# Modulation weights multiplied in the branch stages, and squares added by VectorE before TensorE sums them

## What was changed

The 48 products (`ada`) leave the up stage of half 0 and stand in the three branch stages, two before each of the 8 merges. The matmuls that sum `mod` over the partitions leave the third norm pair for the second. For four norms of half 0 (mem, z1, z2, z3) VectorE adds squared blocks 1 to 6 onto block 0 as they come, and TensorE sums two blocks (0 and 7) in place of eight, after all eight squares are ready. In half 1 nothing changes.

```diff
-        ... ("ss3", 2), ("up", 32), ("down", 8), ("ss5", 1), ("mod_cols", 1), ("ss6", 1), ("mod_rows", 8),
+        ... ("ss3", 1), ("mod_cols", 1), ("ss4", 1), ("mod_rows", 8), ("up", 32), ("down", 8), ("ss5", 1), ("ss6", 1),
+ADDED = {key: n + 1 for n, key in enumerate(((0, "mem"), (0, "z1"), (0, "z2"), (0, "z3")))}
...
# TensorE
+            def sums_of_added(hf, name):
+                b = bank()
+                for k in (0, KB - 1):
+                    pe.wait_ge(S["sq_ready"], SQUARES[hf][name] + KB)
+                    if k == 0:
+                        pe.wait_ge(S["sq_added"], ADDED[hf, name])
+                    for t in range(TH):
+                        last = mm(b[:, t:t + 1], sqT[:, k, t * P:(t + 1) * P], ones[:, 0:1],
+                                  start=k == 0 and t == 0, stop=k == KB - 1, skip_group_check=True)
+                sq_seen[0] += KB
+                results(last)
-            def norm():
-                sums(KB)
+            def norm(added=None):
+                if added in ADDED:
+                    sums_of_added(*added)
+                else:
+                    sums(KB)
...
                 if hf == 0:
-                    sums(KB)
+                    sums_of_added(0, "mem")
...
                 mark("norm1")
-                norm()
+                norm((hf, "z1"))
...
                 mark("norm2")
-                norm()
-                norm()
+                norm((hf, "z2"))
+                if hf == 0:
+                    pe.wait_ge(S["ada_used"], 48)
+                    b = bank()
+                    for j in range(2 * KB):
+                        last = mm(b[:, j:j + 1], mod[:, 0:2, :].rearrange("p a b -> p (a b)")[:, j * P:(j + 1) * P], ones[:, 0:1],
+                                  start=True, stop=True)
+                    results(last)
+                    sums(KB)
+                    for s in range(2, 6):
+                        if s == 4:
+                            spread()
+                        for half in range(2):
+                            b = bank()
+                            results(mm(b[:, :], ones[:, :], mod[:, s, half * 512:(half + 1) * 512], start=True, stop=True))
+                    tick(8.0)
+                else:
+                    norm()
...
                 mark("norm3")
+                norm((hf, "z3"))
                 norm()
-                if hf == 0:
-                    (the same block of matmuls, up to tick(8.0))
-                else:
-                    norm()
# ScalarE: the evacuations of mod_cols and of the 8 mod rows move with them
# VectorE
+            def add_squares(hf, name):
+                for k in range(KB - 1):
+                    ve.wait_ge(S["sq_ready"], SQUARES[hf][name] + k + 1)
+                    if k:
+                        st(ve.tensor_tensor(sqT[:, 0, :], sqT[:, 0, :], sqT[:, k, :], ALU.add),
+                           S["sq_added"] if k == KB - 2 else None)
+            def ada(a):
+                s = a % 6
+                if a == 0:
+                    ve.wait_ge(S["ada_b_in"], 16)
+                if s == 0:
+                    st(ve.tensor_copy(c_now, silu_c[:, a // 6:a // 6 + 1]))
+                ve.wait_ge(ada_landed[a % ADA_RING], 16 * (a // ADA_RING + 1))
+                st(ve.scalar_tensor_tensor(mod[:, s, :], ada_ring[:, a % ADA_RING, :], c_now[:, 0:1], mod[:, s, :],
+                                           ALU.mult, ALU.add), S["ada_used"])
...
                 for n in range(3):
                     until(hf, f"branch{n}", 0.66)
                     for k in range(KB):
+                        if hf == 0:
+                            for a in range(16 * n + 2 * k, 16 * n + 2 * k + 2):
+                                ada(a)
                         until(hf, f"branch{n}", (8 + k / 2) / 12)
                         evacuated(lin[f"branch{n}"] + k + 1)
...
+                if (hf, "z1") in ADDED:
+                    add_squares(hf, "z1")
                 until(hf, "out", 0.95)
...
                 for k in range(FF_BLOCKS):
-                    if hf == 0:
-                        for a in range(6 * k // 4, 6 * (k + 1) // 4):
-                            (the same product)
                     until(hf, "up", (k + 1) / FF_BLOCKS)
```

More of the change, by code:

```diff
@@ L104 @@
         ("gate0", 8), ("branch0", 8), ("gate1", 8), ("branch1", 8), ("gate2", 8), ("branch2", 8), ("out", 8), ("ss1", 1),
-        ("kv_mem_k", 4), ("ss2", 1), ("kv_mem_v", 2), ("q_mem", 4), ("o_mem", 8), ("ss3", 2), ("up", 32), ("down", 8), ("ss5", 1), ("mod_cols", 1), ("ss6", 1), ("mod_rows", 8),
+        ("kv_mem_k", 4), ("ss2", 1), ("kv_mem_v", 2), ("q_mem", 4), ("o_mem", 8), ("ss3", 1), ("mod_cols", 1), ("ss4", 1), ("mod_rows", 8), ("up", 32), ("down", 8), ("ss5", 1), ("ss6", 1),
         ("cq", 5), ("misc", 2), ("ss_latent", 2), ("fox_v", 2), ("uq", 4), ("ukv", 4), ("fox_q", 2), ("fox_k", 2), ("fcum", 1),
@@ L117 @@
     LIN[_h]["end"] = _at
+SQUARES = [{}, {}]
+_at = 0
+for _h in range(HALVES):
+    for _name, _n in (("x0", 8), ("mem", 8), ("z1", 8), ("x1", 8), ("z2", 8), ("x2", 8), ("z3", 8), ("x3", 8), ("latent", 5), ("next", 8)):
+        if _h and _name in ("x0", "mem", "next"):
+            continue
+        SQUARES[_h][_name] = _at
+        _at += _n
+ADDED = {key: n + 1 for n, key in enumerate(((0, "mem"), (0, "z1"), (0, "z2"), (0, "z3")))}
 def ks_out(h, t):
@@ L381, in build @@
                  "vfox_back x2_back mem_saved kv_saved mla_saved rows_saved x2_saved "
-                 "w_used lin_ready lin_evacuated sq_ready diag_ready rbc_ready h_ready mem_ready "
+                 "w_used lin_ready lin_evacuated sq_ready sq_added diag_ready rbc_ready h_ready mem_ready "
                  "ones_ready acc_zero sig_c x_ready silu_ready v_sq_ready vstd_ready vs_ready wsp_ready yb_ready pooled_ready "
@@ L855, in dense @@
                     norm()
+                mark("up")
+                linear_fm(hT, 32, first_wait=h_block)
+                h_seen[0] += KB
+                mark("down")
+                pe.wait_ge(S["hid_ready"], FF_BLOCKS * (hf + 1))
+                for m in range(KB):
+                    b = bank()
+                    for q in range(4):
+                        w = take()
+                        for k in range(KB):
+                            last = mmw(b[:, 0:W], w[:, k * P:(k + 1) * P], hid[:, q * KB + k, :],
+                                       start=q == 0 and k == 0, stop=q == 3 and k == KB - 1)
+                        release[0] += 1
+                        tick(3.55)
+                    results(last)
+                mark("norm3")
+                norm((hf, "z3"))
+                norm()
                 mark("cq")
@@ L1180, in dense @@
                 norm_std(D)
+                if hf == 0:
+                    evac(mod_cols, width=2 * KB)
                 residual_squares(1)
                 norm_std(D)
+                if hf == 0:
+                    for s in range(2, 6):
+                        for half in range(2):
+                            evac((gate2[:, half * 512:(half + 1) * 512] if s == 5 else mod[:, s, half * 512:(half + 1) * 512]))
                 if hf == 0:
@@ L1191, in dense @@
                 norm_std(D)
-                if hf == 0:
-                    evac(mod_cols, width=2 * KB)
                 residual_squares(2)
                 norm_std(D)
-                if hf == 0:
-                    for s in range(2, 6):
-                        for half in range(2):
-                            evac((gate2[:, half * 512:(half + 1) * 512] if s == 5 else mod[:, s, half * 512:(half + 1) * 512]))
                 until(hf, "cq")
@@ L1559, in dense @@
                 if hf == 0:
+                    add_squares(0, "mem")
                     spread(lin["ss_mem"])
@@ L1622, in dense @@
                 attend(hf, "mem")
+                if (hf, "z2") in ADDED:
+                    add_squares(hf, "z2")
                 until(hf, "norm2")
                 residual(cols[:, COLS["g3"]], lin["ss3"])
-                spread(lin["ss3"] + 1)
+                spread(lin["ss4"])
                 scale_blocks(hT, xT, cols[:, COLS["g4"]], KB, S["h_ready"])
-                if hf == 0:
-                    ve.wait_ge(S["ada_b_in"], 16)
                 for k in range(FF_BLOCKS):
-                    if hf == 0:
-                        for a in range(6 * k // 4, 6 * (k + 1) // 4):
[L1632 to L1637, removed]
                     until(hf, "up", (k + 1) / FF_BLOCKS)
@@ L1640, in dense @@
                     st(ve.tensor_tensor(hid[:, k, :], hid[:, k, :], hid[:, k, :], ALU.mult), S["hid_ready"])
+                if (hf, "z3") in ADDED:
+                    add_squares(hf, "z3")
                 until(hf, "norm3")
```

## What the kernel has to compute

```python
# first block
h = rmsnorm(x, g_norm[0])
q, k, v, su, sv, pc, gate = split_columns(h @ w_in)
branches = stack([window_sink_attention(q, k, v, sinks), spatial_gating(su, sv, ...), multiscale_pool(pc, ...)])
proj = einsum('bsnc,ncd->bsnd', branches, w_branch)          # 3 x (512 -> 1024)
merged = sum(sigmoid(gate) * proj, axis=branch)
x = x + rmsnorm(merged @ w_out, g_norm[1])                   # z1, x1
mem_n = rmsnorm(mem, g_mem)
x = x + rmsnorm(memory_attention(rmsnorm(x, g_norm[2]), mem_n, ...), g_norm[3])   # z2, x2
x = x + rmsnorm(square(relu(rmsnorm(x, g_norm[4]) @ w_up)) @ w_down, g_norm[5])   # z3, x3
# second block
mod = silu(c) @ w_ada + b_ada                                # (1, 1024) @ (1024, 6144)
shift1, scale1, gate1, shift2, scale2, gate2 = mod.reshape(6, 1024)
h = rmsnorm(x, norm1_g) * (1 + scale1) + shift1
x = x + gate1 * (attention_pair(h @ w_in2) @ w_o)
h2 = rmsnorm(x, norm2_g) * (1 + scale2) + shift2
x = x + gate2 * peer(h2)      # per token 8 x 16 rows of peer_u, dotted with h2, and of peer_v, combined
```

## The kernel as it stood

| | |
|---|---|
| median of 3 runs | 2729.17 us (2727.84 to 2742.07) |
| the profiled execution | 2729.09 us, span 2727.0 us |
| PE busy | 2040.0 us, 75% |
| DVE busy | 1343.2 us, 49% |
| ACT busy | 418.8 us, 15% |
| POOL busy | 1123.9 us, 41% |
| granted TensorE clock, mean | 0.837 |
| chain that ended last | PE 58%, POOL 17%, issue 9%, DVE 8%, DMA 6% |
| of it, dense matmuls (L557) | 43% of the span |
| sums of squares (L625) | 520 matmul records, 81.3 us, 3% of the chain |

### One profiled run, no edit

The page is one execution under the profiler, slowest core; times in us unless marked ns, Lnnn a source line. Parts: engine busy times, 40 slices in busy tenths (PEclk is TensorE's granted clock), DMA queues, the critical chain, the costliest instruction groups (busy, mean ns, idle before and its releaser), DMA issues.

```text
span 2727.0 us, 26711 instructions
## 1 busy us (share of the span) xinstructions
PE 2040.0 (75%) x9570; PEld 1427.3 (52%) x9570; DVE 1343.2 (49%) x2958; ACT 418.8 (15%) x1060; POOL 1123.9 (41%) x1089
## 2 busy tenths in 40 slices
PE   8899989999989968987999999878821113333454
PEld 6788778887566757865777764444600000000111
DVE  2301136203424998876754448212787886564100
ACT  2311131001432122122100013431100000000000
POOL 2000002000001444425555545334677667777775
PEclk9899889998969978988899989989955555665688
DMA  6244429542415978977999989678999989999998
GB/s 236 64 153 148 130 99 377 203 154 84 129 55 180 391 277 293 359 297 271 374 398 388 399 339 387 210 271 305 363 389 357 340 323 377 367 364 410 409 409 349
DMA packets 214725, 779.14 MB, mean 286 GB/s; under 512 B 23891, under 2 KB 26515, under 8 KB 213571
## 3 DMA queue, kind: packets, MB, share of 16 engines
q0 software_dynamic: 155136, 564.97, 54.9%
q1 hardware_dynamic: 57272, 207.44, 21.6%
q10 hardware_dynamic: 2187, 5.04, 0.5%
HBM read 770.77 MB, written 6.58 MB: 285 GB/s over the span
## 4 chain that ended last, share of the span: by engine, by line
PE 58%; POOL 17%; issue 9%; DVE 8%; DMA 6%; ACT 2%; ACTq 0%; DVEq 0%; POOLq 0%; SPq 0%
PE bank L557 43%; POOL main L492 17%; DMA main<-in_peer_v,idxT 5%; PE bank L725 5%; PE bank L625 3%; PE bank L662 2%; PE bank L680 2%; DVE main L1457 1%; PE bank L671 1%; PE bank L634 1%; ACT main L1000 0%; DMA main<-in_peer_u,idx 0%; PE bank L688 0%; DMA main<-in_w_spT 0%; DVE main L1391 0%
## 5 line engine op out<-in xcount | busy, mean ns | idle before, releaser
L557 PE MATMUL bank<-main,ring 128*128 128x256 f32 x4864 | 1076.4, 383 | 15.1 <-DVE main L1616 8.5
L557 PEld LDWEIGHTS bank<-main,ring 128*128 128x128 f32 x4864 | 929.2, 192 | 168.7 <-issue 22.4
L492 POOL DMA_INDIRECT main<-in_peer_u,idx x512 | 553.0, 1080 | 440.2 <-DVE dots L1457 242.6
L725 PE MATMUL bank<-main,score_a 128*32 128x512 f32 x2048 | 360.0, 837 | 470.4 <-DMA main<-in_peer_v,idxT 470.4
L492 POOL DMA_INDIRECT main<-in_peer_v,idxT x512 | 534.5, 1044 | 370.0 <-PE bank L725 232.3
L725 PEld LDWEIGHTS bank<-main,score_a 128*32 128x32 f32 x2048 | 73.2, 135 | 717.2 <-issue 716.5
L1457 DVE CUSTOM_DVE_ANT_0 main<-main 128x1024 f32<-128x1024 f32 x256 | 313.5, 1225 | 154.9 <-DMA main<-in_peer_u,idx 149.8
L1457 DVE CUSTOM_DVE_ANT_0 main<-main,h_a 128x1024 f32<-128x1024 f32 x256 | 313.7, 1225 | 92.9 <-DMA main<-in_peer_u,idx 85.4
L1000 ACT ACTIVATE main<-bank 128x256 f32<-128x256 f32 (+4 forms) x346 | 146.2, 439 | 864.0 <-PE bank L557 827.0
L557 PE MATMUL bank<-ring,main 128*128 128x512 f32 (+3 forms) x624 | 236.2, 538 | 0.7 <-DVE main L1346 0.7
L485 POOL DMA_DIRECT2D main<-in_w_ada x48 | 25.4, 535 | 451.3 <-DVE main L1636 451.3
(11 more groups left out here) (218 smaller groups left out, 1326.5 us busy)
## 6 DMA issues: line engine op xcount, KB each, us to landing
ring<-in_w_stream SPq DMA_DIRECT2D x370, 512.0 KB, 5.5
main<-in_w_ada POOLq DMA_DIRECT2D x48, 512.0 KB, 7.0
main<-in_peer_u,idx POOLq DMA_INDIRECT x512, 6.5
main<-in_peer_v,idxT POOLq DMA_INDIRECT x512, 7.6
main<-in_sub_keys SPq DMA_DIRECT2D x2, 1024.0 KB, 9.3
main<-rows_d SPq DMA_DIRECT2D x1, 1536.0 KB, 10.4
main<-in_xT ACTq DMA_DIRECT2D x1, 1024.0 KB, 5.2
main<-in_memT POOLq DMA_DIRECT2D x1, 1024.0 KB, 8.8
```

The lines of the kernel that those rows point to most:

```text
L492: gp.indirect_dma_start(rows_buf[:, slot, :], None, table, bass.IndirectOffsetOnAxis(ap=where, axis=0)).then_inc(landed[slot], 16)
L557: ins = pe.matmul(o, lhsT, rhs, **kw)
L725: last = mm(y_bank[half][g * CG:(g + 1) * CG, :], w_wide[:, lo:lo + CG], (v_rows, u_rows)[second][:, slot, half * 512:(half + 1) * 512], s ...
```

## Measured

Run time stayed within half a per cent, up by 0.35%.

The changed kernel takes 2742.64 us (median of 42 runs, 2731.62 to 2754.21) where the kernel before takes 2733.06 us beside it (42 runs, 2721.62 to 2747.37): 9.6 us more, a ratio of 1.0035 with a 95% interval of 1.0025 to 1.0046. The interval leaves out 1, so the kernel is slower, and it is within the 0.5% band. The profiled execution has a span of 2744.0 us.

What follows compares the result with a forecast made beforehand. TensorE was taken to bound half 0's dense stages, with VectorE's late merges moving onto that path. From 2729 us, 16 of cost less some 7.5 of gain gave 2737.5 us, range 2727 to 2746.

Steps and rivals of the forecast that it cites:

- That the merges end late, and by how much: Branch stages, half 0: VectorE needs 26.3 us from the first block against 12.1; output projection's wait grows from 1.46 to about 15.
- That the first two branches hide the lag behind the next gates but for 1 us: After branches 0 and 1, half 0: four banks hide VectorE's lag behind the next gates (4 x 3.5 us), except about 1 us.
- The output projection at a lower clock: Output projection of half 0, after its longer wait for the merges: starts on a lower clock, costing 1.7 us.
- The added squares: Half 0's norms: four matmuls left after VectorE's additions, 2 us less three times, 6 us; memory norm's sum +0.7 us.
- The modulation matmuls, neutral between the two norm pairs: Second norm pair pays what the third gets back (6.75 us of columns); up projection starts warm, gaining up to 2 us.
- That loads in the branch stages might starve the weights (the route to 2750 us): Branch stages: 512 KB product loads and weights crowd queues, TensorE waits for weights, time 2750 us; slower by over 0.5%: 0.23.
- The sum: Whole kernel: 2729 + 16 - 7.5 = 2737.5 us, with the experts' schedule only shifting with half 0.

## Afterwards

### Why the prediction was right, and where its terms were off

The main cause of the 9.6 us is the order of VectorE's work. Two products of 128x1024 (2.6 us) stand before each of the eight merges of a branch, and in the last branch nothing hides them: VectorE worked 26.2 us from its first merge to its last, and TensorE waited 14.67 us at the output projection instead of 1.46. With the slower start of that projection the products cost 17.2 us of half 0's path; the added squares and the moved modulation matmuls gave 4.0 and 3.6 us back. With the same 48 products and loads in the same three stages, but a pair after each gate block and none between the merges, that wait was 1.46 us again, the branch stages took 125.94 us instead of 140.94, and the kernel took 2721.81 us beside 2734.2 us of the kernel before (ratio 0.9956, 0.9938 to 0.9974). Placed where the change put them, the kernel takes 2742.64 beside 2733.06 us.

- **That the merges end late, and by how much.** The prediction counted 26.3 us of work from the first block on against 12.1 us of blocks, and a wait of about 15 us. Measured: 26.2 us and 14.67 us. Right. (It counted 2.65 us for a pair of products, where the trace of the kernel before has 2.61 for two; with the pauses between instructions a pair came to 2.64.)
- **That the first two branches hide the lag behind the next gates but for 1 us.** TensorE waited 1.54 us once, at the gates of the last branch, and not at those of the middle one. Right; with the last branch's products alone put ahead of its merges the wait at the output projection fell by 9.2 us.
- **The output projection at a lower clock, put at 1.7 us.** It took 30.11 instead of 27.89 us, 2.2 us more, with a granted clock of 0.50 in its first 4.2 us. Mechanism right, size low by 0.5. The cost of the products was so 17.2 us (15.0 in the branch stages, 2.2 behind) where 16 was predicted.
- **The added squares, put at 6 us gained in three norms and 0.7 us lost in the memory norm.** Put into the kernel before alone, they brought the latent projections of half 0 (an early stage of the second block, the landmark) forward by 4.0 us, while the time, 2729.18 beside 2731.78 us (ratio 0.9979, 0.9954 to 1.0004), shows no effect beyond the noise. The norms themselves were sized about right: from the end of the projection to the spread they took 2.0, 1.5 and 1.9 us less. Two terms were missed. The memory norm does not wait 0.7 us longer: TensorE stands 4.73 us for all the squares and the additions instead of 1.48, and the next 64 matmul records run at a lower clock, 16.6 to 17.0 us instead of 15.75; with the shorter sum taken off, 2.2 to 2.7 us are lost up to the spread. And the matmuls around each norm came out faster or slower with the clock, which the prediction left out: the stretches held from 2.5 us gained to 1.3 lost in the kernel before. Without the additions the changed kernel reached the latent projections 11.3 us later (the stretch of the second norm pair took 46.62 instead of 40.78 us), but 1.7 us of that stretch lie ahead of the norm, so the additions are not shown to be worth all of it.
- **The modulation matmuls, neutral between the two norm pairs, with up to 2 us for a warm start of the up projection.** With these matmuls put back into the third norm pair, the second pair's stretch took 10.5 us less, the third's 11.1 us more, and the up projection 3.1 us more. Neutral to 0.6 us; the warm start was sized low by 1 us.
- **That loads in the branch stages might starve the weights (the route to 2750 us).** No wait of TensorE for a weight showed in the changed kernel's branch stages; its two waits there and at the output projection were for ScalarE and VectorE. The loads had little to spare all the same: with the last branch's 16 products back to back ahead of its merges, VectorE waited 5.2 us for their loads while the transfers stood at 404 to 424 GB/s.
- **The sum.** Predicted 8.5 us more (its terms of gain add up to 7.3, put at 7.5), measured 9.6; half 0 alone shows 11.2 us at the start of its latent projections, 1.6 of them before the branch stages, where kernels with the same code differ by as much. With the measured terms it is 17.2 for the products, less 4.0 for the additions, less 3.6 for the modulation matmuls: 9.6 us. The products and the modulation matmuls were sized low by 1.2 and 1.6 us, the additions high by 1.3, so the misses partly cancelled. That this comes out at the measured 9.6 to the tenth is luck: the changed kernel without the additions came 11.3 us later, not 4.0. That the rest of the program only shifts with half 0 held to no better than the scatter: from the landmark to the end seven traces took 2037.7 to 2055.3 us, in no order with the changes.

What stays open: why the pair-after-gates order gained 12.4 us in time against 5.7 us at the landmark (the interval runs from 7 to 17 us), why putting the modulation matmuls back cost 8 us by the medians against 3.6 at the landmark, and what decides the level of TensorE's clock around the norms from one kernel to the next.

### What to carry to other kernels

Work that fills an engine's idle time must stand in that engine's order where the idle time is, not in the loop next to it: in the changed kernel VectorE idled 27.5, 16.3 and 14.2 us under the three branches' gates, and the products stood behind that, in the loop that paced the next stage. Ask of each insertion what waits for the last item of its loop; a lag that four banks hide in two branches is paid in full at the third, where the next stage waits for everything. And pace a prefetched stream over the whole gap: the last branch's 16 products waited 5.2 us for loads when they stood back to back, and for none in pairs 3.5 us apart.

### What the runs showed of the hardware that was not expected

- A shorter sum over partitions was worth more or less than its own matmuls, by TensorE's granted clock behind it: the 64 matmul records behind the norm of the output projection took 13.98 us (clock 1.00) behind the 1.02 us sum of the changed kernel and 15.72 us (0.89) behind the 4.15 us sum of the kernel before. The short sum alone does not decide it: with the last branch's products moved ahead of its merges, they took 15.66 us (0.89) behind the same 1.02 us sum.
- In the branch stages two streams of 512 KB loads, the weights and the modulation weights, moved 317 GB/s on average over 126 us without a wait of TensorE or VectorE for either, when a pair of products stood after each gate block. Stretches of 16 and 24 us at 409 and 411 GB/s passed without a wait for a load in that kernel and in the changed one; VectorE waited for loads only where 16 products stood back to back.
